# Six subtractions and one weight product trade places between VectorE and GpSimd at the end of a linear-attention half

### What does this kernel compute?

```python
def even_output(gla_o, ml_h, p, gla_norm_w, ml_norm_w, w_out, dtype):
    go = head_rms_norm(gla_o.transpose(0, 2, 1, 3), gla_norm_w) * jax.nn.silu(p['gg']).reshape(...)
    mo = head_rms_norm(ml_h.transpose(0, 2, 1, 3), ml_norm_w) * jax.nn.sigmoid(p['mo']).reshape(...)
    y = jnp.concatenate([go.reshape(B, T, -1), mo.reshape(B, T, -1)], axis=-1).astype(dtype)
    return y @ w_out
# and, for every layer, the modulation of each sub-layer:
m_lat = (jax.nn.silu(c) @ mod_w[layer] + mod_b[layer])[:, None, :]
```

### What does the change do?

All six low parts of `gt` are made on VectorE, with one semaphore: tiles 0 to 3 in unit 10 behind the gating, ahead of the numerators of unit 10, and tiles 4 and 5 behind them, where they were. VectorE's last modulation block, which stood in unit 10 behind the gating, goes to unit 11, behind the inverse roots and the sum of squares there, ahead of the first two mLSTM gatings. GpSimd makes none of these low parts.

```diff
-                if un == 10:
-                    for t in range(TILES - G_LATE):
-                        pool.wait_ge(g_hi.sem, t + 1)
-                        pool.wait_ge(*own.last())
-                        pool.tensor_tensor(u[:, 0:HEADS, 1, tile(t)], gt[:, t, :, :],
-                                           u[:, 0:HEADS, 0, tile(t)].bitcast(F32), ALU.subtract).then_inc(*own.one(g_lo))
...
+            def g_low(tiles):
+
+                for t in tiles:
+                    dve.wait_ge(g_hi.sem, t + 1)
+                    dve.wait_ge(*own.last())
+                    dve.tensor_tensor(u[:, 0:HEADS, 1, tile(t)], gt[:, t, :, :], u[:, 0:HEADS, 0, tile(t)].bitcast(F32),
+                                      ALU.subtract).then_inc(*own.one(g_lo))
...
                 if un == 11:
-                    for t in range(TILES - G_LATE, TILES):
...
+                    g_low(range(TILES - G_LATE, TILES))
...
                 if 5 <= un < 5 + TILES:
                     gated(0, un - 5, 7, un - 4)
-                if un + 1 < P2_SLOTS:
+                if un == 10:
+                    g_low(range(TILES - G_LATE))
+                if un <= 9:
                     project_left(p2_blocks(un + 1))
                 if un == 11:
+                    project_left(p2_blocks(un))
                     gated(1, 0, 4, 1)
                     gated(1, 1, 7, 2)
                     inverted(4, 10, 11)
...
-                    pe.wait_ge(g_lo.sem, TILES - G_LATE)
-                    pe.wait_ge(g_lo_late.sem, G_LATE)
+                    pe.wait_ge(g_lo.sem, TILES)
```

More of the change, by code:

```diff
@@ L363, in build @@
         late_used, cx_hh_ready, cx_hl_ready = map(sem, ("late_used", "cx_hh_ready", "cx_hl_ready"))
-        g_lo_late = sem("g_lo_late")
         act_own, dve_own, pool_own = map(sem, ("act_own", "dve_own", "pool_own"))
```

### Where does the old version spend its time?

How to read it: one execution, slowest core, us unless ns; L and a number is a source line. 1 busy time by engine, 2 the same in 40 slices (tenths; PEclk the granted TensorE clock), 3 DMA queues, 4 the chain that set the end, 5 groups by cost and what they waited for, 6 DMA issues and landing times.

```text
span 1764.3 us, 26539 instructions
## 1 busy us (share of the span) xinstructions
PE 1703.2 (97%) x9744; PEld 1479.1 (84%) x9744; DVE 930.0 (53%) x1468; ACT 755.3 (43%) x1208; POOL 544.9 (31%) x249
## 2 busy tenths in 40 slices
PE   6899999997999999999999999999999999999997
PEld 2677888896899999999988888997568988888876
DVE  6777976667966656666523364001774632222344
ACT  3563444775433232332333455212884433334442
POOL 1123123453222223322222323322004334444442
PEclk8999999998999999999999999999999999999998
DMA  8324223433333343332311122121322223323221
GB/s 338 139 72 142 72 98 109 132 120 143 120 120 132 108 143 109 130 136 103 108 60 60 60 72 84 60 96 60 102 79 75 82 72 95 98 98 103 89 91 60
DMA packets 66588, 184.08 MB, mean 104 GB/s; under 512 B 5920, under 2 KB 26784, under 8 KB 65200
## 3 DMA queue, kind: packets, MB, share of 16 engines
q1 hardware_dynamic: 44784, 164.69, 27.3%
q10 hardware_dynamic: 21696, 17.88, 3.5%
HBM read 180.40 MB, written 2.15 MB: 103 GB/s over the span
## 4 chain that ended last, share of the span: by engine, by line
PE 79%; DVE 7%; ACT 1%; issue 1%; POOL 0%; ACTq 0%; DVEq 0%
PE ps L2366 26%; PE ps L2793 13%; PE ps L2365 12%; PE ps L2446 4%; PE ps L2379 4%; PE ps L2790 3%; PE ps L2725 2%; PE ps L2927 2%; PE ps L2906 2%; PE ps L2940 2%; PE ps L2452 1%; DVE raw L1454 1%; PE ps L2349 1%; DVE v_a L1495 1%; PE ps L2459 1%
## 5 line engine op out<-in xcount | busy, mean ns | idle before, releaser
L692 POOL TENSOR_TENSOR wsp<-raw,wsp 128x1024 fp32r<-128x1024 f32 x185 | 458.2, 2477 | 1123.2 <-ACT wsp L762 1122.9
L762 ACT ACTIVATE wsp<-raw 128x1024 fp32r<-128x1024 f32 x185 | 196.3, 1061 | 432.8 <-PE ps L2366 330.0
L2365 PE MATMUL ps<-v_a,wsp 128*128 128x384 f32 x1008 | 342.7, 340 | 0.0
L2366 PE MATMUL ps<-v_b,wsp 128*128 128x386 f32 x1008 | 340.2, 337 | 0.0
L2793 PE MATMUL ps<-hsp,wsp 128*128 128x512 f32 x984 | 277.7, 394 | 2.5 <-DVE hsp L2012 2.5
L2793 PEld LDWEIGHTS ps<-hsp,wsp 128*128 128x128 f32 x984 | 183.6, 188 | 45.9 <-issue 4.4
L2366 PE MATMUL ps<-uf,wsp 128*128 128x512 f32 x888 | 201.4, 389 | 0.0
L2366 PEld LDWEIGHTS ps<-uf,wsp 128*128 128x128 f32 x888 | 166.7, 188 | 34.6
L2366 PEld LDWEIGHTS ps<-v_b,wsp 128*128 128x128 f32 x1008 | 193.5, 192 | 0.0
L2365 PEld LDWEIGHTS ps<-v_a,wsp 128*128 128x128 f32 x1008 | 189.2, 188 | 0.0
L2029 DVE SCALAR_TENSOR_TENSOR conv<-apad,vec,conv 128x770 f32<-128x770 f32 (+1 forms) x44 | 47.6, 1082 | 204.2 <-ACT conv L1199 204.2
(11 more groups left out here) (320 smaller groups left out, 2532.3 us busy)
## 6 DMA issues: line engine op xcount, KB each, us to landing
raw<-in_weights SPq DMA_DIRECT2D x281, 512.0 KB, 3.8
nab<-in_nabias ACTq DMA_DIRECT2D x32, 256.0 KB, 3.0
start_w<-in_start SPq DMA_DIRECT2D x6, 1024.0 KB, 20.8
h<-in_x SPq DMA_DIRECT2D x4, 768.0 KB, 14.0
mD<-rows_scratch ACTq DMA_DIRECT2D x12, 256.0 KB, 4.3
mqs<-rows_scratch ACTq DMA_DIRECT2D x12, 256.0 KB, 5.2
h<-in_x ACTq DMA_DIRECT2D x2, 1536.0 KB, 6.3
start_w<-in_start SPq DMA_DIRECT2D x4, 512.0 KB, 12.1
```

The lines of the kernel that those rows point to most:

```text
L692: pool.tensor_tensor(w[:, 1, :], raw[:, raw_index(s) % 4, :], w[:, 0, :].bitcast(F32), ALU.subtract)\
L762: act.activation(split_of(s)[:, 0, :], raw[:, raw_s % 4, :], ACT.Copy).then_inc(*own.one(hi_ready))
L2365: pe.matmul(cx, w, x_cx[:, k, xp, :], start=first, stop=last)
L2366: mm = pe.matmul(lat, w, x_lat[:, k, xp, :], start=first, stop=last)
```

### How long did it take before?

| | |
|---|---|
| median of 3 runs | 1765.99 us (1759.31 to 1766.04) |
| the profiled execution | 1766.1 us, its span 1764.3 us |
| TensorE busy | 1703.2 us (97%) |
| VectorE busy | 930.0 us (53%) |
| ScalarE busy | 755.3 us (43%) |
| GpSimd busy | 544.9 us (31%) |
| mean granted TensorE clock | 0.988 of full speed |

### What was predicted before the run?

The prediction took TensorE to bound the kernel, standing still twice for VectorE; its 1.7 us earlier start was to turn into later waits, and numerators 1.3 to 2.3 us later added about 1.5 us to 1766: 1767.5 us, range 1759.5 to 1771.0.

### Did it help?

The kernel needs nearly the same time, 0.2% more.

With the change the kernel takes 1768.51 us (median of 12 runs, 1765.97 to 1770.66) against 1765.76 us before (12 runs, 1759.31 to 1770.61). The ratio is 1.002, with a 95% interval of 1.0011 to 1.0028: 0.1 to 0.3% slower, about 2 to 5 us. The profiled execution took 1768.87 us, its span 1767.1 us.

A forecast was written before the change was run, and what follows sets the result against it.

The forecast's parts named there:

- TensorE's first wait, for the last low part of `gt`, gets shorter by about 1.7 us.: At TensorE's 4.1 us wait before output block 0: four low parts take 3.0 us, block 0 starts about 1.7 us sooner.
- That start is not what ends the stage: On TensorE behind block 0's start: the 1.7 us gain turns into waits for first gatings and a longer second wait.
- The block doesn't fill VectorE's idle time of 3.38 us but comes after it.: VectorE, unit 11: the modulation block stands behind the sum of squares awaiting ScalarE, so the 3.38 us stay idle.
- Ahead of it, the sum of squares comes 0.5 us sooner; behind it, 0.74 us of slack absorb a part.: VectorE, unit 11: 0.5 and 0.74 us come off the block's cost, leaving numerators 1.3 to 2.3 us later.
- The block costs 2.5 us, up to 3.5 us if GpSimd stretches it.: VectorE's modulation block in unit 11: 2.5 us undisturbed, up to 3.5 us if GpSimd's next weight subtraction stretches it.
- The rival: TensorE stops a third time, runs at the lower clock, weights are delayed: about 1775 us; slower by over 0.5%, chance 0.06.
- The other rival: VectorE's modulation fits beside the waits and the first gain remains: about 1764 us; no separate chance given.
- The sum: For the whole kernel: about 1.5 us added to 1766, a little slower; within 0.5% given 0.89.

### Why was the prediction right in direction and short in size?

The main cause of the slower time: VectorE's last modulation block was put between a sum of squares, for which VectorE waits on ScalarE, and the mLSTM gatings. There it is in series with everything that leads to the last low parts of `ml_t`, for which TensorE waits, and it takes 4.5 us (408.50 to 413.02 us), since GpSimd's next weight subtraction falls into it. With that block moved alone and four low parts left on GpSimd, the stretch from the last `gt` gating to TensorE's start on the second half of output block 0 was 32.46 us; with the whole change it was 32.44 us, and before 29.02 us. With the block a few instructions earlier, inside VectorE's wait for ScalarE, and all six low parts still on VectorE, it was 27.83 us, and the kernel took 1763.69 us: 4.8 us less than with the change and 0.14% less than before. With the low parts moved alone, and the block left in unit 10 behind them, it was 31.59 us: the two moves do not add, since there the block and the low parts together hold up TensorE's start on block 0. The stretches are those of one profiled execution of each kernel.

- *TensorE's first wait, for the last low part of `gt`, gets shorter by about 1.7 us.* Right: TensorE started block 0 at 402.67 us instead of 404.11 us, 1.4 us sooner. The four low parts took 3.25 us (3.0 forecast; 3.08 us in the two runs in which no GpSimd instruction lay beside them), the two late ones 1.49 us (1.5 forecast).
- *That start is not what ends the stage: it turns into waits for the first mLSTM gatings and a longer wait for the last low part.* Right but for the last: the gain became part of a new stop of 3.6 us for the first gating, while the stop for the last low part did not get longer (5.3 us, before 5.5 us).
- *The block doesn't fill VectorE's idle time of 3.38 us but comes after it.* Right: VectorE waited the same 3.38 us for ScalarE and then began the block at 408.50 us.
- *Ahead of it, the sum of squares comes 0.5 us sooner; behind it, 0.74 us of slack absorb a part.* Right: 0.67 us (407.70 for 408.37 us), and the slack was used up whole.
- *The block costs 2.5 us, up to 3.5 us if GpSimd stretches it.* This is the term that was mis-sized: it took 4.5 us, and with what stands around it 4.64 us (413.16 - 407.70 - 0.82, the last being the sum with its gap). The numerators of unit 11 came 3.34 us later (415.19 for 411.85 us), not 1.3 to 2.3 us. The bound of 3.5 us was the price of the stretched block in its old place, taken as if it were a property of the block. Both before and after the change the second product ends 1.08 us after the GpSimd instruction beside it, which is nearly its undisturbed 1.22 us. With the change GpSimd's subtraction of 128x1024 ends at 408.90 + 3.02 = 411.92 us and the product at 409.65 + 3.35 = 413.00 us. Before, the GpSimd instruction beside it was a low part of 128x512 that ended at 398.02 us, and the product ended at 399.10 us and took only 2.29 us. The right price stood in the trace before the change, at the next block, where a weight subtraction runs beside it:

```profile
395.68 2.34 POOL L735 TENSOR_TENSOR u<-gt,u 128x512 fp32r<-128x512 f32 x1
...
431.38 3.44 POOL L692 TENSOR_TENSOR wsp<-raw,wsp 128x1024 fp32r<-128x1024 f32 x1 [19.44 <-ACT wsp L762]
```

```profile
432.50 3.40 DVE L1454 SCALAR_TENSOR_TENSOR raw<-raw,c_both 128x1024 f32<-128x1024 f32 x1
```

That product took 3.40 us, and ended again 1.08 us after the subtraction (435.90 - 434.82). With GpSimd's weight subtraction made to wait until the block was done, the product took 1.22 us and the stretch fell by 2.14 us, which is 3.35 - 1.22 = 2.13 us.

The Trainium skill's page "SBUF — State Buffer" (section "Who interferes with whom") says that a VectorE instruction with both inputs in SBUF contends with a GpSimd instruction that reads SBUF; its section "Summary: rules for kernel authors" says that the second to issue blocks fully until the first finishes. The trace agrees: the block's first product, which had started before the subtraction, took its undisturbed 1.23 us while the subtraction took 0.66 us more than alone (3.02 for 2.36 us), and the second product ended 1.08 us after the subtraction (413.00 - 411.92).

- *The rival: a third stop of TensorE at a lower clock gives 1775 us.* It didn't come. The stop was there, and the next half block took longer (415.61 to 420.79 us, 5.2 us, where it took 4.3 us; the granted clock was 0.51 from 414.05 to 417.2 us), but TensorE still waited 5.3 us for VectorE afterwards. With GpSimd's subtraction held back TensorE stopped nearly as long for the gating, 3.2 us, and 2.14 us of the loss in the stretch were gone all the same.
- *The other rival: the modulation fits beside the waits, 1764 us.* It did not with the change as it stands, because of its place behind the sum of squares. With the block ahead of that sum it does, and the kernel took 1763.69 us.

The sum added 1.5 us to the time; 2.75 us between the medians (1768.51 - 1765.76) and 3.42 us in the stretch were measured. How much of the overlap's 2.14 us reaches the kernel's time is not shown: with GpSimd's subtraction held back the kernel took 1768.16 us, and with the block moved alone 1767.61 us, neither clear of the scatter.

### What carries over to other kernels?

Work that is put into an engine's idle time has to stand ahead of the instruction that waits, not behind it: VectorE took its instructions in the order of the program, and the place in that order decided here between a block that cost nothing and one paid in full (a stretch of 27.83 or 32.44 us). When two engines disturbed each other here, the price was the rest of the other engine's instruction, so it has to be worked out from what will run beside the work in its new place and not from how long it took in the old one. And a shorter wait was worth nothing here, as the later wait was fed by another chain: the 1.4 us gained at the first became part of a 3.6 us stop.

### What did the runs show of the hardware that was not expected?

- GpSimd disturbed some of VectorE's instructions and not others, and in these traces their inputs tell them apart. With GpSimd's weight subtraction held back, it (411.62 to 413.98 us) lies beside VectorE's two mLSTM gatings, which read one input from PSUM: they take 1.65 us, as they do without GpSimd beside them, and GpSimd takes its undisturbed 2.36 us. The modulation products, with both inputs in SBUF, did not pass it unharmed: with the change the second grew from 1.22 to 3.35 us, and GpSimd's subtraction from 2.36 to 3.02 us.
- VectorE's four low parts took 3.08 us undisturbed (3.25 us with the change), less than half the 7.62 us that GpSimd needed for the same four beside the modulation block; with that block gone from beside them GpSimd took 5.78 us.
- The length of TensorE's stop did not tell how long it then ran at the lower of its two clocks (a granted clock of 0.50, 1.2 GHz, against 1.00, 2.4 GHz). With the low parts moved alone it stood still for 5.63 us and the half block behind that took 6.77 us, and before the change 4.08 us were followed by 5.75 us; but with the change a stop of only 2.70 us was followed by 5.82 us (402.67 to 408.49), and with the block inside the wait one of 2.54 us by 4.24 us, all at 1.00. Two stops of 5.46 us were followed by 0.50 from 423.8 to 427.4 us (before the change) and from 426.7 to 431.4 us (the low parts moved alone). Why they differ stays open.
